# Expert weights loaded as one 16 KB run per partition, with the row and column orders that follow

### What is the reference?

```python
def rmsnorm(x, gain):
    y = xf * lax.rsqrt(jnp.mean(xf * xf, axis=-1, keepdims=True) + EPS)
    return y * gain

# group top-1 of 4, expert top-2 of 8 in that group; combine[n, e] holds token n's weight for expert e
gu = jnp.einsum('nd,edf->nef', xt, w_gate_up[sl])
gate, up = jnp.split(gu, 2, axis=-1)
act = jax.nn.silu(gate) * up * combine[:, sl, None]
y = y + jnp.einsum('nef,efd->nd', act, w_down[sl])
return x + y
```

### What does the change do?

An expert's matrix rows go to partitions in another order. Before, slot s held rows s*512 + k*128 + p on partition p, for k = 0 to 3: four runs of 4 KB, 512 KB apart. Now it holds rows s*512 + 4p + k: four neighbouring rows, one run of 16 KB. The down slots before held 1024 of the 2048 columns for rows k*128 + p, four runs of 4 KB; now slot 4 holds rows 4p and 4p+1 with all their columns and slot 5 rows 4p+2 and 4p+3.

Everything that has to agree with this order follows:

- h2 is written with its columns reordered within each quarter, so that the transposed tokens stand as the weight rows do;
- the gain is loaded a second time in that order (gfp), and xt uses it;
- the columns of gate and up are read in pairs, two of every four floats, so that act_t comes out in the order of the down rows; the copy to gu puts the pairs apart;
- a down step now reads both slots 4 and 5: f = 0, 1 (g = 0) slot 4, f = 2, 3 (g = 1) slot 5. So the wait for slot 5 stands in the first step, and SP reloads slot 4 only after all four steps.

```diff
+    gfp = rb("gfp", [P, KT])
...
+            sp.dma_start(gfp[:].rearrange("p (q j) -> p q j", q=4), i_["norm_ffn"][0].rearrange("(q p j) -> p q j", q=4, j=4)).then_inc(S("router_in"), 16)
...
-                src = gexp_w[bass.ds(e, 1), s_ * 512:(s_ + 1) * 512, :].rearrange("e (k p) c -> p (e k) c", p=P)
-                dst = (RING[:, s_, :] if place is None else place[:]).rearrange("p (k c) -> p k c", k=4)
+                src = gexp_w[bass.ds(e, 1), s_ * 512:(s_ + 1) * 512, :].rearrange("e (p k) c -> p (e k c)", k=4)
+                dst = RING[:, s_, :] if place is None else place[:]
             else:
-                src = down_w[bass.ds(e, 1), :, (s_ - 4) * 1024:(s_ - 3) * 1024].rearrange("e (k p) c -> p (e k) c", p=P)
-                dst = RING[:, s_, :].rearrange("p (k c) -> p k c", k=4)
+                src = down_w[bass.ds(e, 1), :, :].rearrange("e (p k) c -> p (e k c)", k=4)[:, (s_ - 4) * 4096:(s_ - 3) * 4096]
+                dst = RING[:, s_, :]
...
-                    sp.wait_ge(S("down_done"), n * 4 - (2 if s_ == 4 else 0))
+                    sp.wait_ge(S("down_done"), n * 4)
...
-            act.activation(h2[:, tt, :], x_sb[:, tt, :], ACT.Copy, scale=stat[:, 8 + tt:9 + tt]).then_inc(S("n2_x"), 1)
+            act.activation(h2[:, tt, :].rearrange("p (c j q) -> p c j q", c=4, j=4), x_sb[:, tt, :].rearrange("p (c q j) -> p c j q", c=4, j=4),
+                           ACT.Copy, scale=stat[:, 8 + tt:9 + tt]).then_inc(S("n2_x"), 1)
...
+                        cols = w[:, j * 1024 + c // 2 * 512:j * 1024 + (c // 2 + 1) * 512].rearrange("p (q k) -> p q k", k=4)
                         mm = pe.matmul(px[1][c * 32:(c + 1) * 32, 0:256], xt[:, j, s_ * 32:(s_ + 1) * 32],
-                                       w[:, j * 1024 + c * 256:j * 1024 + (c + 1) * 256],
+                                       cols[:, :, c % 2 * 2:c % 2 * 2 + 2],
...
             for c in range(4):
-                if c % 2 == 0:
-                    pe.wait_ge(S(f"expert{4 + c // 2}"), (n + 1) * 16)
                 for f in range(4):
                     g, h = f // 2, f % 2
+                    if c == 0 and h == 0:
+                        pe.wait_ge(S(f"expert{4 + g}"), (n + 1) * 16)
                     mm = pe.matmul(pj[1][f * 32:(f + 1) * 32, c % 2 * 512:(c % 2 + 1) * 512], act_t[:, h, g * 32:(g + 1) * 32],
-                                   RING[:, 4 + c // 2, f * 1024 + c % 2 * 512:f * 1024 + (c % 2 + 1) * 512], start=True, stop=True)
+                                   RING[:, 4 + g, h * 2048 + c * 512:h * 2048 + (c + 1) * 512], start=True, stop=True)
...
-            dve.tensor_copy(gu[:], px[1][:, 0:256]).then_inc(S("gu_ready"), 1)
+            dve.tensor_copy(gu[:].rearrange("p (h q) -> p h q", h=2), px[1][:, 0:256].rearrange("p (q h) -> p h q", h=2)).then_inc(S("gu_ready"), 1)
```

More of the change, by code:

```diff
@@ L641, in r_logit_pe @@
     def r_logit_pe(pe, c):
-        pe.wait_ge(S("router_in"), 64)
+        pe.wait_ge(S("router_in"), 80)
         pe.wait_ge(S("r_hi"), V("r_hi") + 4 * c + 4)
@@ L1717, in _ @@
         dve.wait_ge(S("r_lturned"), V("r_lturned") + 1)
-        dve.wait_ge(S("router_in"), 64)
+        dve.wait_ge(S("router_in"), 80)
         for tt in range(TT):
@@ L1784, in turned_rows @@
             dve.tensor_tensor(xt[:].rearrange("p j (q s) -> p j q s", q=4), px[0][:].rearrange("p (j q s) -> p j q s", j=4, q=4),
-                              gffn[:].rearrange("p (q j) -> p j q", q=4).unsqueeze(3).to_broadcast([P, 4, 4, 32]), ALU.mult).then_inc(S("xt_ready"), 1)
+                              gfp[:].rearrange("p (q j) -> p j q", q=4).unsqueeze(3).to_broadcast([P, 4, 4, 32]), ALU.mult).then_inc(S("xt_ready"), 1)
         mark_rows(0)
```

### What did one profiled run look like?

One profiled execution on the slowest core, in us unless ns is written; L12 is line 12 of the kernel. 1 busy time (PEld: TensorE's weight loads), 2 busy tenths in 40 slices (PEclk: granted clock), 3 DMA queues, 4 the chain that ended last, 5 costly groups with the idle time before them and its releaser, 6 DMA issues.

```text
span 1788.0 us, 27300 instructions
## 1 busy us (share of the span) xinstructions
PE 1521.6 (85%) x10756; PEld 935.0 (52%) x10756; DVE 611.9 (34%) x1093; ACT 571.5 (32%) x945; POOL 617.5 (35%) x482
## 2 busy tenths in 40 slices
PE   6999999989999998996987777777878777777777
PEld 5988888888877877862332223222322222222222
DVE  2361333447647534114323222222323132222223
ACT  5443454443454454432212121211112121212111
POOL 4795886687797888850000000000000000000000
PEclk9999999999999998998999999999999999999999
DMA  8852555444355388955999999999999999999998
GB/s 280 233 214 99 188 188 177 154 147 158 143 184 192 93 296 295 331 189 224 409 410 409 410 410 409 410 410 410 410 409 410 410 410 410 409 410 410 409 410 317
DMA packets 184071, 549.58 MB, mean 307 GB/s; under 512 B 19092, under 2 KB 21448, under 8 KB 183368
## 3 DMA queue, kind: packets, MB, share of 16 engines
q1 hardware_dynamic: 183752, 548.68, 80.5%
q10 hardware_dynamic: 256, 0.03, 0.0%
HBM read 540.27 MB, written 8.39 MB: 307 GB/s over the span
## 4 chain that ended last, share of the span: by engine, by line
SPq 46%; PE 38%; DVE 6%; issue 3%; DMA 3%; POOL 2%; ACT 2%; DVEq 0%; ACTq 0%
SPq L1450 45%; PE pj L462 22%; PE pj L469 6%; POOL wr L426 2%; PE px L1638 2%; PE px L1654 1%; PE px L1164 1%; DMA ring<-in_w_gate_up 1%; PE pj L1677 1%; DMA gsb<-gates_d 1%; PE px L958 1%; PE pj L1622 1%; ACT wr L421 1%; DVE st L1178 1%; DMA ring<-in_w_in 1%
## 5 line engine op out<-in xcount | busy, mean ns | idle before, releaser
L426 POOL TENSOR_TENSOR wr<-ring,wr 128x512 fp32r<-128x512 f32 (+1 forms) x472 | 613.7, 1327 | 172.0 <-ACT wr L421 166.0
L462 PE MATMUL pj<-wr,hr 128*128 128x512 f32 x1920 | 457.7, 396 | 9.3 <-ACT wr L421 6.5
L462 PEld LDWEIGHTS pj<-wr,hr 128*128 128x128 f32 x1920 | 359.3, 190 | 88.3 <-ACT wr L421 7.0
L1654 PE MATMUL px<-ring,xt 128*32 128x256 f32 x4032 | 286.1, 434 | 137.2 <-DMA ring<-in_w_gate_up 134.5
L421 ACT ACTIVATE wr<-ring 128x512 fp32r<-128x512 f32 (+1 forms) x480 | 284.6, 616 | 248.7 <-PE pj L462 168.1
L1654 PEld LDWEIGHTS px<-ring,xt 128*32 128x32 f32 x4032 | 131.5, 122 | 299.5 <-DMA ring<-in_w_gate_up 184.9
L1638 PE MATMUL px<-yt,ohwt 128*128 128x512 f32 x512 | 251.5, 618 | 0.0
L1825 DVE TENSOR_TENSOR x_sb<-x_sb,px 128x512 f32<-128x512 f32 x256 | 176.0, 687 | 203.0 <-PE px L1638 203.0
L1564 ACT ACTIVATE xg<-pj 128x512 f32<-128x512 f32 x33 | 19.7, 597 | 552.0 <-PE pj L1622 552.0
L1677 PE MATMUL pj<-ring,act_t 128*32 128x512 f32 x1024 | 131.2, 607 | 62.7 <-DVE ohwt L1819 56.8
L1638 PEld LDWEIGHTS px<-yt,ohwt 128*128 128x128 f32 x512 | 84.2, 188 | 168.9 <-DVE x_sb L1825 90.6
(11 more groups left out here) (325 smaller groups left out, 875.0 us busy)
## 6 DMA issues: line engine op xcount, KB each, us to landing
ring<-in_w_gate_up SPq DMA_DIRECT2D x126, 2048.0 KB, 23.7
ring<-in_w_down SPq DMA_DIRECT2D x64, 2048.0 KB, 23.8
ring<-in_w_in SPq DMA_DIRECT2D x44, 2048.0 KB, 7.7
ring<-in_w_out SPq DMA_DIRECT2D x8, 2048.0 KB, 8.6
ring<-in_w_branch SPq DMA_DIRECT2D x8, 1024.0 KB, 5.1
gsb<-gates_d SPq DMA_DIRECT2D x12, 512.0 KB, 5.9
ring<-in_w_branch SPq DMA_DIRECT2D x8, 512.0 KB, 6.7
ahead<-in_w_gate_up SPq DMA_DIRECT2D x2, 2048.0 KB, 8.1
```

Of the source, the lines that this page charges most:

```text
L426: e.tensor_tensor(half(lo), src, half(hi).bitcast(F32), ALU.subtract).then_inc(S(done), 1)
L462: mm = pe.matmul(bank[:, tt * 512:(tt + 1) * 512], a_(ah, tt), wu[wh], start=first and n == 0, stop=last and n == 2)
L1654: mm = pe.matmul(px[1][c * 32:(c + 1) * 32, 0:256], xt[:, j, s_ * 32:(s_ + 1) * 32], w[:, j * 1024 + c * 256:j * 1024 + (c + 1) * 256], st ...
```

### How long did it take before?

| | us |
|---|---|
| median of three runs | 1794.68 |
| range of the runs | 1787.12 to 1795.65 |
| span of the profiled execution | 1788.0 |
| PE busy | 1521.6 (85%) |
| ScalarE, VectorE, GpSimd busy | 571.5, 611.9, 617.5 |
| bytes read from HBM | 540.27 MB |

### Did it help?

Faster: a run takes 1.6% less time than it did.

The changed kernel takes 1762.49 us (median of four runs, 1760.43 to 1766.14), where the kernel before took 1793.21 us beside it (1787.12 to 1795.65). The ratio is 0.9839, with a 95% interval of 0.9821 to 0.9858: faster by 1.6%. The prediction was 1763 us. The profiled execution has a span of 1761.0 us, 27.0 less than the 1788.0 of before.

A forecast was written before the change was run, and what follows sets the result against it. Engines bound the first part, DMA transfers the expert stage. 1788.0 - 36.8 (rate) + 3 (slot 4) + 2 (tail) + 0.4 (h2) = 1756.6 us of span, 1763 us on the median's scale, 1.8% faster; range 1746 to 1782.

The forecast's parts named there:

- Rate: Expert stage: 184 transfers of 2 MB fall from 5.12 to 4.92 us each with 16 KB runs, saving 36.8 us.
- two extrapolations: Time of a 16 KB packet: 611 ns by the 2 to 4 KB step, 616 to 621 by 4 to 8 KB.
- Slot 4: Run-up of the expert stage: slot 4's later reload idles the DMA engines once, 0 to 4 us, taken as +3.
- Tail: End of the span: down and combine now start from slot 5's last landing, 11.1 us, costing +2 us (1 to 3).
- the slack that the forecast had left there: Steady state: TensorE keeps two gaps of 2.7 and 2.8 us per item, so the DMA sets the period.
- h2: The two copies making h2, 1.99 us each, read x in steps of 16 B; +0.4 us.
- the bound of 6 us: Upper bound for h2: at 2.5 times the time, both copies together would lose 6 us.
- gu and gfp: The stepped copy of gu, hidden under slot 5's wait, and the gfp load beside busy PE: costed at nothing.
- (a): Expert loads: rate stops at that of 8 KB and 11.4 KB loads, 418 to 420 GB/s; 1782 us; chance 0.10.
- (b): Expert loads: no gain in rate, only the costs remain; 1800 us on the median's scale; chance 0.08.
- (c): Gate and up matmuls: operand in pairs slows TensorE, at twice 1820 us, slower by 1.4%; chance 0.10.
- The 6.7 us added for the median: Offset from the profiled span of 1788.0 us to the median of three runs of before, added to the forecast span.

The follow-up runs named there:

- pieces2: The changed kernel with each slot loaded by two DMAs of 8 KB per partition; 1773.71 us, ratio 0.9888 to the kernel before.
- gate_only: Against the kernel before, only gate and up slots in 16 KB runs, with the h2 and gain edits, down part as before; 1768.92 us, ratio 0.9865.
- down_only: Against the kernel before, only down slots in 16 KB runs, with column pairs, new waits and gu copy; 1784.14 us, ratio 0.9955.
- warm2: The changed kernel with the first two down matmuls made twice more before the wait for slot 5; 1764.49 us, ratio 0.9854 to the kernel before.
- pieces4: The changed kernel with each slot loaded by four DMAs of 4 KB per partition; 1802.55 us, ratio 1.0051 to the kernel before.

### Why the prediction came out as it did

**Rate (-36.8 forecast, some -40 measured): mechanism right, size off.** The forecast took 4.92 us per transfer, the middle of two extrapolations (611 and 616 to 621 ns per packet). Measured are 612.5 ns and 4.90 us: the extrapolation from 2 to 4 KB was the one to take. The single 8 KB transfers of before, at 418 and 420 GB/s, read a little low against pieces2's 422, and the other extrapolation leaned on them.

**Slot 4 (+3): right**, 2.7 us by the windows, at 875 to 880 us.

**Tail (+2 forecast, +5.9 measured): the step that failed** is "it ends 11.1 us after the landing". It took the durations of the down part from before, where TensorE's clock stood at 1.00 through that part. Now the clock falls at the new wait; gate_only and down_only tie this to the down order, and warm2, with the clock held, shows 10.9 us. In after's last item the part takes 14.3 us from the first matmul behind the wait (1741.95 to 1756.21), 3.2 more than forecast; 0.45 us more lies between the landing at 1741.5 and that matmul, and the rest of the 3.9 is rounding. The size varies: the tail is 19.5 us here and 18.1 to 18.4 in the five other traces with this down order and no repeats. The kernel before had a row that could have warned, slot 2's matmuls at 3.51 us behind a wait. In the steady state the same delay lies under the transfers, and took more than half of the slack that the forecast had left there.

**h2 (+0.4 forecast, +3.3 measured): a mis-sized term.** The lower of two values of the nearest row was taken, and the bound of 6 us was too high. ScalarE's copy took 1.97 times as long. The sentences on the Trainium skill's page "SBUF — State Buffer" had it the right way round: the copies take one float of each 16-byte line and paid 1.92 us each; the matmul operand takes two, and its median is 388 ns in the lines above, and a slot's 16 matmuls took 1.93 us plain (gate_only's last item has that in its trace) and 2.03 in pairs (down_only): 5%, not the nothing that the rule says.

**gu and gfp (0): right.** The copy of gu takes 425 ns, and the load of gfp is issued beside TensorE's output projection.

**The rivals.** (a), a rate that stops at 418 to 420, is out with 428. (b), no gain, is what pieces4 shows for 4 KB runs: 1802.55 us, near the 1800 given for it. (c), a slow operand in pairs, is out: a first gate and up without waits takes 7.51 us where it took 7.11, far from 13.3.

**The sum** fits by errors that cancel: that 1763 and 1762.49 agree to half a microsecond is luck. The stretch of the transfers gave 4.6 us more than forecast; the tail cost 3.9, h2 2.9 and the mixers 2.2 more, so the span of 1761.0 is 4.4 above the 1756.6 forecast. The 6.7 us added for the median, from three runs of before, were too many: after's median lies 1.5 us above its profiled span. A run's time lies 1.8 to 1.9 us above its own span wherever both are on record; the rest of the 6.7 came from a profiled execution of before that was shorter than most.

### What carries over to other kernels?

Where transfers bind, read the packet time at each length that the trace has and split it into a fixed part and a part by length; here that made 410, 422 and 428 GB/s for 4, 8 and 16 KB, and by the same line, as an estimate, the next doubling could only save half of the 9 ns in each 612.5. A layout for longer runs moves work elsewhere: look for an operand that ends up read in steps on a path with no cover, as the h2 copies were. And price matmuls behind a newly placed wait at the lower clock too, unless a row shows that such a wait leaves it up. Look for such rows in the trace at hand: the kernel before had slow matmuls behind a wait (3.51 us for 1.93) in the same item.

### What was not expected of the hardware?

- The clock fell in a pause for slot 5 of 1.64 us, with another of 1.96 us just ahead of it in the same item: 1.00 to 0.50, and the six matmuls behind it took 3.62 us. The length of the wait alone does not tell it here: behind 2.40 us at slot 3 the clock stayed at 1.00 (the steady item of after), behind 2.38 us in the same place it fell to 0.50 (warm2's last item).
- ScalarE's copy of 128 x 2048 floats read in steps of 16 bytes took 3.92 us instead of 1.99; VectorE's copy from PSUM in steps of 8 bytes took 425 ns, as without steps (424 ns). On ScalarE that is nearly a factor of two.
- SP now waits for buffers where it stood in the issue itself. SP's waits in the kernel after, 830 to 1761 us (in total, times, longest):

```profile
SPq L1452 <- PE pj L1681: 508.4, 31, 17.9
SPq L1452 <- PE px L1658: 308.2, 122, 28.0
```

In before they were 33.9 and 28.9 us in 17 waits, since an issue took 4.78 us itself (the median of L1450's gate and up loads; the earlier trace rows has one of 4.92). With a quarter of the runs two issues in a row take 0.85 us (the timeline of the steady item), and SP reaches the next wait early. The expert stage got nothing from that: the transfers set its pace either way, as pieces4 shows, where SP waits too and the rate is that of before.
